# Output projection of an encoder layer: another order of weight casts, residual squares and a row sum

### What does this kernel compute?

```python
h = h + rms_norm(mixed @ w_o, g_mix_post)
hn = rms_norm(h, g_ffn_pre)
ff = (silu(hn @ w_gate) * (hn @ w_up)) @ w_down
h = h + rms_norm(ff, g_ffn_post)
```

### What was edited?

When block b of the projection has ended, ScalarE casts weight block b + 2 first and then evicts block b; before, it evicted block b first (with whatever squares or mixed tiles followed in that step) and then cast block b + 2. The squares of the first half's residual come two in each of four steps; before, they came as two, four and two in three. The first inverse root (`o_inverse_rms(0)`) follows the eviction of block 7, and the second (`h_inverse_rms(0)`) the eviction of block 13. VectorE makes the low halves of the weights at other places among its residuals, sums and normalizations, and TensorE takes the row sum `add_up_h(0)` in block 13 after the seventh group of matmuls instead of the second.

```diff
-                beside = {0: [lambda m=m: square_h(m) for m in (0, 1)],
-                          1: [lambda m=m: square_h(m) for m in (2, 3, 4, 5)],
-                          2: [lambda m=m: square_h(m) for m in (6, 7)]}
+                beside = {0: (0, 1), 1: (2, 3), 2: (4, 5), 3: (6, 7)}
                 for b in range(KT + 5):
-                    if b:
-                        weight_hi(b + 1)
-                    if b == KT:
-                        o_inverse_rms(0)
+                    weight_hi(b + 2)
                     projected(b)
                     if b in (2, 3):
                         for k in range(MP_):
                             mixed_hi((b - 2) * MP_ + k)
-                    if b >= KT:
-                        for step in beside.get(b - KT, []):
-                            step()
-                weight_hi(KT + 6)
+                    if b == KT - 1:
+                        o_inverse_rms(0)
+                    for m in beside.get(b - KT, ()):
+                        square_h(m)
+                weight_hi(KT + 7)
+                projected(KT + 5)
                 h_inverse_rms(0)
-                normed_hi(0, 0)
-                normed_hi(0, 1)
-                weight_hi(KT + 7)
-                normed_hi(0, 2)
-                projected(KT + 5)
-                normed_hi(0, 3)
-                normed_hi(0, 4)
+                for m in range(2):
+                    normed_hi(0, m)
+                weight_hi(OUT_BLOCKS)
                 projected(KT + 6)
-                weight_hi(OUT_BLOCKS)
-                for m in range(5, KT):
+                for m in range(2, 6):
                     normed_hi(0, m)
+                weight_hi(OUT_BLOCKS + 1)
                 projected(KT + 7)
-                weight_hi(OUT_BLOCKS + 1)
+                for m in range(6, KT):
+                    normed_hi(0, m)
...
                     residual(0, m)
-                    if m in (2, 5, 7):
-                        weight_lo_out(KT + 2 + (2, 5, 7).index(m))
+                    if m in (0, 4, 7):
+                        weight_lo_out(KT + 2 + (0, 4, 7).index(m))
                 for m in range(KT):
                     add_square(m, h_square[m])
-                    if m == 4:
+                    if m == 3:
                         weight_lo_out(KT + 5)
...
                         normed_lo(0, m - 1)
-                    if m == 3:
+                    if m == 1:
                         weight_lo_out(KT + 7)
...
-                    project(KT + m, {0: (4, lambda: add_up_o(0)), 5: (1, lambda: add_up_h(0))}.get(m, (None, None)))
+                    project(KT + m, {0: (4, lambda: add_up_o(0)), 5: (6, lambda: add_up_h(0))}.get(m, (None, None)))
```

### What does the profiler show before the change?

How to read it: one execution, slowest core, us unless ns; L and a number is a source line. 1 busy time by engine, 2 the same in 40 slices (tenths; PEclk the granted TensorE clock), 3 DMA queues, 4 the chain that set the end, 5 groups by cost and what they waited for, 6 DMA issues and landing times. The chain is left out here.

```text
span 2207.8 us, 30845 instructions
## 1 busy us (share of the span) xinstructions
PE 2123.3 (96%) x11518; PEld 1794.6 (81%) x11518; DVE 1292.2 (59%) x1958; ACT 951.8 (43%) x1550; POOL 428.0 (19%) x255
## 2 busy tenths in 40 slices
PE   8999999999999999989999998899899999999997
PEld 8988888888888888778888887777688888878785
DVE  3404675755846657447777777476866767552432
ACT  6314355453543544535555555445423323343422
POOL 1100000000000000111111110114054554434444
PEclk9999999999999999999999999999999999999998
DMA  5111012111120120221111110443322222344542
GB/s 186 60 60 58 34 63 68 43 52 57 48 67 33 62 67 24 83 96 44 44 44 43 43 43 24 147 173 129 115 82 81 91 77 89 137 150 167 176 147 89
DMA packets 79101, 181.82 MB, mean 82 GB/s; under 512 B 6976, under 2 KB 27776, under 8 KB 77344
## 3 DMA queue, kind: packets, MB, share of 16 engines
q1 hardware_dynamic: 79008, 180.56, 23.7%
HBM read 142.13 MB, written 38.40 MB: 82 GB/s over the span
## 5 line engine op out<-in xcount | busy, mean ns | idle before, releaser
L88 PE MATMUL h_bank<-hn_hi,w_hi 128*128 128x512 f32 (+2 forms) x952 | 371.1, 390 | 2.8 <-ACT raw L716 1.6
L90 PE MATMUL h_bank<-hn_hi,w_lo 128*128 128x512 f32 (+2 forms) x952 | 353.4, 371 | 0.0
L89 PE MATMUL h_bank<-hn_lo,w_hi 128*128 128x512 f32 (+2 forms) x952 | 353.0, 371 | 0.0
L88 PEld LDWEIGHTS h_bank<-hn_hi,w_hi 128*128 128x128 f32 x952 | 179.0, 188 | 33.3 <-issue 8.7
L90 PEld LDWEIGHTS h_bank<-hn_hi,w_lo 128*128 128x128 f32 x952 | 178.7, 188 | 27.9
L89 PEld LDWEIGHTS h_bank<-hn_lo,w_hi 128*128 128x128 f32 x952 | 179.1, 188 | 26.4 <-issue 3.8
L716 ACT COPY raw<-h_bank 128x512 f32<-128x512 f32 (+2 forms) x119 | 63.9, 543 | 279.8 <-PE h_bank L90 249.4
L2053 POOL TENSOR_TENSOR w_lo<-w_raw,w_hi 128x1024 fp32r<-128x1024 f32 x54 | 132.8, 2460 | 167.9 <-ACT w_hi L2087 167.9
L2087 ACT CAST w_hi<-w_raw 128x1024 fp32r<-128x1024 f32 x79 | 82.6, 1047 | 163.4 <-PE f_bank L90 143.3
L1129 POOL MEMSET ckv_hi<- 128x224 f32 x1 | 0.3, 285 | 778.8 <-POOLq L585 778.8
L895 DVE TENSOR_TENSOR w_lo<-w_raw,w_hi 128x1024 fp32r<-128x1024 f32 x52 | 63.5, 1221 | 138.2 <-ACT w_hi L696 138.2
(11 more groups left out here) (401 smaller groups left out, 5339.4 us busy)
## 6 DMA issues: line engine op xcount, KB each, us to landing
w_raw<-in_w_ffn SPq DMA_DIRECT2D x82, 512.0 KB, 3.7
w_raw<-in_w_hgrn SPq DMA_DIRECT2D x54, 512.0 KB, 3.3
raw_up<-in_w_ffn SPq DMA_DIRECT2D x18, 512.0 KB, 4.7
hidden<-gate_blocks SPq DMA_DIRECT2D x34, 256.0 KB, 2.0
w_raw<-in_w_out SPq DMA_DIRECT2D x15, 512.0 KB, 3.6
w_raw<-in_w_head SPq DMA_DIRECT2D x9, 512.0 KB, 5.8
X<-in_x SPq DMA_DIRECT2D x8, 520.0 KB, 9.4
values<-values_h SPq DMA_DIRECT2D x32, 128.0 KB, 1.7
```

The lines of the kernel that those rows point to most:

```text
L88: pe.matmul(out, wh, xh, start=start, stop=False)
L89: pe.matmul(out, wh, xl, start=False, stop=False)
L90: return pe.matmul(out, wl, xh, start=False, stop=stop)
```

### How long did it take before?

| | before |
|---|---|
| median of 3 runs | 2208.74 us (2208.66 to 2208.94) |
| the profiled execution's own time | 2209.65 us |
| its span in the profile | 2207.8 us |
| mean granted clock | 0.992 |
| busy over the span: TensorE, VectorE, ScalarE, GpSimd | 96%, 59%, 43%, 19% |
| 1398.2 to 1443.0 us, blocks 0 to 7: TensorE, VectorE, ScalarE, GpSimd busy | 44.16, 17.53, 20.64, 7.78 us of 44.80 |
| 1443.0 to 1494.4 us, blocks 8 to 15 | 46.69, 40.77, 27.38, 12.98 us of 51.40 |
| 1494.4 to 1549.7 us, the first direct gate and up blocks | 46.94, 37.57, 31.41, 18.62 us of 55.30 |

### What was predicted before the run?

The prediction took TensorE to bound the kernel, except where a weight block or row sum comes late. Its sum was 2208.7 - 2.5 (second half) + 1.05 (first half) = 2207.3 us; it predicted 2207.2 us, range 2204.2 to 2209.6.

### Faster or slower?

Run time stayed within half a per cent, up by 0.19%.

The kernel became slower: 2212.41 us (median of 15 runs, 2209.7 to 2216.95) against 2208.41 us (15 runs, 2204.52 to 2209.45), a ratio of 1.0019 with a 95% interval of 1.0013 to 1.0026. That is 4.0 us more, where 2207.2 us had been forecast. A second measurement of the same pair gave 1.0018 (1.0009 to 1.0027). The profiled execution took 2212.12 us, with a span of 2210.3 us and a granted clock of 0.989, against 2209.65 us, 2207.8 us and 0.992.

What follows compares the result with a forecast made beforehand.

Steps and rivals of the forecast that it cites:

- the waits in the second half go: Second half, 1395 to 1520 us: TensorE's 3.2 us for weight blocks and 1.4 us for the row sum vanish, 4.6 us.
- the first half loses about 1.05 us: First half: block 4 is cast before four mixed tiles, so its low half comes later and the 0.60 us wait grows 1.05.
- the weight half of block 15 costs about 1.4 us: Second half: block 15's weight half, queued behind the first normalized tiles, makes TensorE wait about 1.4 us.
- the inverse root starts about 0.8 us later: Second row sum: the root waits for block 13's end, a cast and two evictions, starting about 1480.2 instead of 1479.41.
- normalization ends no earlier: Before the first gate block: with the root later, normalization ends no earlier, so TensorE, 4.6 us ahead, waits for it.
- I keep about 2.5 us: Second half: of the 4.6 us of removed waits, about 2.5 us remains as gain after waits for block 15 and normalization.
- The way to the other side that the prediction named: GpSimd's subtractions stretch normalization, nothing of 2.5 us is kept: 2210 us, within 0.2%; slower by over 0.2% got 0.04.
- the shift is carried on behind the gate block: After the gate block: the VectorE chain starts from its end, so the shift carries through to 2207.3 us.
- the prediction's list of waits: TensorE, 1395 to 1520 us: 3.8 us in three pieces for weight low halves, 1.4 us for the row sum's last addition.

Runs made afterwards that it cites:

- second pair of traces: Both kernels, before and changed, run again unchanged for a second trace each: 2209.30 us before, 2212.93 us changed, ratio 1.0018.

### Why was the prediction wrong?

The main cause: TensorE reached the first gate block earlier, as intended (3.6 us, counted from the start of block 4), but the block's input was ready later. The change made ScalarE cast weight block 17 and evict block 15 ahead of the last two normalized tiles. That let GpSimd start its 2.81 us subtraction for weight block 17 while VectorE made the last two low parts of the input. The two took 4.12 us instead of 1.46, and the gate block waited 3.3 us in all. With that one subtraction held back until the low parts were done, the stretch from block 4 to the gate block's end went from 80.87 to 78.07 us in the trace, and the kernel from a ratio of 1.0019 (interval 1.0013 to 1.0026) to 1.0009 (1.0000 to 1.0018). These intervals overlap, so the size of this one cause rests on the traces.

- *That the waits in the second half go* was right. The two weight waits of 2.24 and 0.93 us and the row sum's 1.4 us fell to 0.21 us in all.
- *That the first half loses about 1.05 us*, because four mixed tiles come a cast later, was right: block 4 waited 1.61 us instead of 0.60. With the tiles cast ahead of the weights again it waited 0.60 us, and the rest did not change.
- *That the weight half of block 15 costs about 1.4 us* was right in kind and size: 1.26 us.
- *That the inverse root starts about 0.8 us later* was right in its cause and a little low: the first normalization came 1.21 us later, counted from block 4 (60.86 against 59.65 us). With the root ahead of the cast and the eviction it came 2.66 us earlier, but the gate block ended only 0.98 us earlier: ScalarE then waited 1.92 us for block 14 to end before a weight cast that stands ahead of the next normalized tiles, and GpSimd's subtraction still met the last low parts.
- *The step that failed is "normalization ends no earlier", used as if it ended at the same time, and so the term "I keep about 2.5 us".* The prediction put the slack between the last low part and its matmuls at 2.2 us (2.35 in the trace) and the root's delay at 0.8 us, so by its own numbers at most 1.4 us could be kept. With GpSimd's subtraction held back, the slack that could be used up was 2.10 us: the next weight cast, which waits for the gate block's end, came 1.19 us after the last low part, where it had come 3.29 us after it in the kernel before. And the normalization did not keep its length: it got 1.89 us longer (18.21 against 16.32 us). Counted from block 4 the sum is 2.10 us of slack, less 1.21 us of later start, less 1.89 us of longer normalization, less 0.61 us because the gate block's end took 1.80 us after the last low part and not 1.19. That is 1.61 us lost in place of 2.5 us kept; with 1.01 us of the first half, 2.6 us. The second pair of traces gives 3.5 us.
- *The way to the other side that the prediction named*, normalization stretched by GpSimd's subtractions, is the one that happened. It was priced at 2210 us, and a loss of over 0.2% was given 4%; the measured loss was 0.19%. The price assumed that the collisions only use up the lead. But one subtraction already met a low part before (2.88 us at 1492.20 us), and the second came on top of a later start, with no lead left to use.
- *The clock had no term in the sum.* With its short waits the gate block ran partly at 1.2 GHz: its last matmuls lasted 0.63 us each where 0.39 is usual. The last three took 1.45 us (1500.58 to 1502.03 us). Where GpSimd was held back the clock stayed at 2.4 GHz, and three matmuls after the same kind of wait took 0.80 us (1501.27 to 1502.07 us). So the clock cost about 0.65 us of the gate block, close to the 0.61 us above.
- *That the shift is carried on behind the gate block* was right: from its end to the last gate block the kernels took 88.20 and 88.15 us before, 88.23 and 88.11 us changed. The 1.3 us that TensorE waits there for a VectorE product, and 2.9 us ahead of block 0, were left out of the prediction's list of waits; the sum did not need them.

What stays open: the medians differ by 4.0 us (2.9 to 5.7 by the interval), the traces by 2.6 to 3.5 us in this stage. The interval holds most of the traces' range, so nothing need be missing. Falls of the clock at other places, which come and go between traces of one kernel, are of the size of the rest, but why six of 26 runs of the changed kernel took over 2214 us was not shown. Taken together the three causes cover the loss: with the root ahead, the mixed tiles first and GpSimd held, the kernel took 2208.89 us, a ratio of 0.9999 (0.9990 to 1.0008).

### What carries over to other kernels?

Waits removed upstream are kept only up to what the consumer's other input allows: work out when each input of the next stage ends under the new order, as well as when the engine is free. When a cast or an eviction moves forward on one engine, ask which GpSimd instruction it sets free, and whether a VectorE instruction on the chain runs at that time. Waits that move can cost more than they did at their old place, if several short ones now fall close together and the clock falls.

### What did the runs show of the hardware?

A VectorE subtraction of 128x512 that took 0.68 us alone took 2.88 us when it started 0.52 us after a GpSimd subtraction of 2.85 us (1488.47 against 1487.95 us), and ended 0.55 us after it. So nearly all of its 0.68 us of work came behind the other's end; it was not merely slowed. GpSimd's subtraction, which had started while a VectorE normalization ran (until 1488.54 us), took 2.85 us in turn, against 2.39 us where it met none (1498.70 us, kernel before). The Trainium skill, page "SBUF — State Buffer", section "Who interferes with whom", says that a VectorE instruction with two SBUF inputs contends with a GpSimd instruction that reads SBUF. The Trainium skill, same page, section "Summary: rules for kernel authors", adds that the second one to issue blocks fully until the first has finished. The traces agree: in all four in which the second subtraction ran beside the last low parts the two took 4.12 us, and in the two in which it was held back 1.95 and 1.96 us.

TensorE's clock fell to 1.2 GHz after a row of short waits, none over 1.81 us, in each of the four traces in which they stood at the gate block's end, and in neither of the two in which GpSimd was held back. TensorE was busy for 1.86 and 1.46 of 3 us before and around the fall in the changed kernel, and for 2.33 and 1.73 of 3 us, without a fall, where GpSimd was held. A single wait of 2.24 us in block 11 passed without a fall in one trace of the kernel before, and the same wait (2.21 us) was followed by one in the other. A wait of 2.89 us ahead of block 0, which every trace has, came with a fall of the clock in five of the eight. So whether a given wait costs clock could not be read from its length here. The Trainium skill, page "TensorE: Matmul & The Clock Gate", section "What's actually happening", says that the gate follows how busy the engine has been, which agrees with 1.86 of 3 us busy in the window ahead of the fall.
